# Where the weight tiles of one half stand among those of the other: a condition on the merged lists of an encoder kernel

## What was changed

`merge` gets one more condition. When the next event of the other list is a P, V or O (each takes a weight tile of its own), and the main event at hand is a U event other than the first of its tile, or a D event other than the first of its tile, the other list stops there; it goes on at the next main event that opens a tile. What was due stays due, so the events held back then stand together. An event that opens an up-projection tile counts as such a place also when a down-projection tile is half used at that point (two of its four D events done). The lists that have P, V or O on the other side are three of the merges in `stages`: those with the feed-forward of half 0 of layer 0 (O alone), half 1 of layer 0 and half 0 of layer 1 (in order of time). No instruction's size or number changes.

```diff
+def splits_tile(e):
+
+    return (e[0] == "U" and e[5] > 0) or (e[0] == "D" and e[4] % 4 > 0)
+
+
 def merge(main, other, until=1.0):
 
     out, n, had = [], 0, 0.0
@@ -178,6 +183,8 @@
     due = 0.0
     for e in main:
         while n < len(other) and due + share(other[n]) * each <= had + 1e-9:
+            if other[n][0] in ("P", "V", "O") and splits_tile(e):
+                break
             due += share(other[n]) * each
             out.append(other[n])
             n += 1
```

## The computation

```python
for l in range(DEPTH):                                   # DEPTH = 2
    h = x @ w_in[l]                                      # 1024 x 1792
    aq, ak, av, bq, bk, bv, cx = jnp.split(h, IN_OFFSETS, axis=-1)
    oa = swa_sink_attention(aq, ak, av, a_sink[l], bias_a)        # window of two chunks
    ob = diff_attention(bq, bk, bv, lam, lam_init, ...)           # causal by chunks
    oc = multiscale_pool(cx, c_pool_w[l], c_scale[l])
    mixed = jnp.concatenate([oa, ob, oc], axis=-1) @ w_o[l]       # 1024 x 1024
    x = layer_norm(ALPHA * x + mixed, ln1_g[l], ln1_b[l])
    x = layer_norm(ALPHA * x + conv_gated_mlp(x, w_up[l], conv_w[l], conv_b[l], w_down[l]),
                   ln2_g[l], ln2_b[l])                            # w_up 1024 x 5632, w_down 2816 x 1024
```

## The kernel as it stood

| what | value |
|---|---|
| time, median of 3 runs | 2513.52 us (2509.40 to 2514.54) |
| profiled execution: own time, span | 2517.25 us, 2515.4 us |
| TensorE (PE) matmuls busy | 2373.7 us (94% of the span) |
| GpSimd (POOL) busy | 1743.2 us (69%) |
| VectorE (DVE) busy | 1412.9 us (56%) |
| ScalarE (ACT) busy | 807.0 us (32%) |
| mean granted TensorE clock | 0.975 of full speed |

### One profiled run, no edit

The page is one execution under the profiler, slowest core; times in us unless marked ns, Lnnn a source line. Parts: engine busy times, 40 slices in busy tenths (PEclk is TensorE's granted clock), DMA queues, the critical chain, the costliest instruction groups (busy, mean ns, idle before and its releaser), DMA issues.

```text
span 2515.4 us, 32194 instructions
## 1 busy us (share of the span) xinstructions
PE 2373.7 (94%) x11352; PEld 1966.2 (78%) x11352; DVE 1412.9 (56%) x2947; ACT 807.0 (32%) x1703; POOL 1743.2 (69%) x2884
## 2 busy tenths in 40 slices
PE   8988888999999999989999998999999999999997
PEld 5777766888887877768888787778888877888885
DVE  4347546665665496236666188246666646654346
ACT  1025214554452131125553022025545411222221
POOL 6743465666666898856667789776565668989884
PEclk8999988999999999999999999999999999999998
DMA  7634332333323232433332332433333222333332
GB/s 229 192 116 120 98 92 66 101 94 92 98 76 92 93 104 87 129 101 99 101 101 77 100 109 84 126 101 97 96 101 94 71 92 88 105 118 114 96 101 76
DMA packets 325583, 259.62 MB, mean 103 GB/s; under 512 B 37611, under 2 KB 274479, under 8 KB 325423
## 3 DMA queue, kind: packets, MB, share of 16 engines
q1 hardware_dynamic: 300096, 221.49, 29.2%
q10 hardware_dynamic: 25327, 36.07, 5.0%
HBM read 236.81 MB, written 20.71 MB: 102 GB/s over the span
## 4 chain that ended last, share of the span: by engine, by line
PE 73%; POOL 10%; DVE 9%; DMA 4%; ACT 2%; issue 2%; ACTq 0%; SPq 0%; DVEq 0%
PE psum L832 38%; PE psum L1070 14%; POOL w_lo L811 6%; PE psum L858 6%; PE psum L955 5%; POOL w_hi L809 4%; PE psum L888 3%; PE psum L911 3%; PE psum L942 2%; DVE room L1354 1%; DMA w_raw<-in_w_up 1%; DMA w_raw<-in_w_in 1%; DVE x_res L1687 1%; DVE conv L1463 1%; DMA w_raw<-in_w_o 1%
## 5 line engine op out<-in xcount | busy, mean ns | idle before, releaser
L811 POOL TENSOR_TENSOR w_lo<-w_raw,w_hi 128x256 fp32r<-128x256 f32 x1440 | 1138.4, 791 | 115.1
L809 POOL CAST w_hi<-w_raw 128x256 fp32r<-128x256 f32 x1440 | 674.3, 468 | 629.1 <-DMA w_raw<-in_w_up 349.5
L832 PE MATMUL psum<-x_hi,w_hi 128*128 128x512 f32 x1792 | 729.0, 407 | 32.0 <-POOL w_lo L811 16.9
L832 PE MATMUL psum<-x_hi,w_lo 128*128 128x512 f32 x1792 | 708.9, 396 | 0.0
L832 PE MATMUL psum<-x_lo,w_hi 128*128 128x512 f32 x1792 | 708.8, 396 | 0.0
L1070 PE MATMUL psum<-w_hi,hid 128*128 128x512 f32 x1408 | 443.8, 396 | 11.3 <-DVE x_res L1687 9.3
L832 PEld LDWEIGHTS psum<-x_hi,w_hi 128*128 128x128 f32 x1792 | 343.8, 192 | 111.8 <-POOL w_lo L811 23.1
L832 PEld LDWEIGHTS psum<-x_hi,w_lo 128*128 128x128 f32 x1792 | 342.4, 191 | 75.0
L832 PEld LDWEIGHTS psum<-x_lo,w_hi 128*128 128x128 f32 x1792 | 343.6, 192 | 68.6 <-issue 2.2
L1463 DVE SCALAR_TENSOR_TENSOR conv<-psum,prm_all,conv 128x511 f32<-128x511 f32 x176 | 131.7, 748 | 460.6 <-ACT conv L1271 460.4
L1070 PEld LDWEIGHTS psum<-w_hi,hid 128*128 128x128 f32 x1408 | 262.0, 189 | 66.9 <-DVE x_res L1687 8.9
(11 more groups left out here) (135 smaller groups left out, 2546.4 us busy)
## 6 DMA issues: line engine op xcount, KB each, us to landing
w_raw<-in_w_up SPq DMA_DIRECT2D x176, 512.0 KB, 3.8
w_raw<-in_w_down SPq DMA_DIRECT2D x88, 512.0 KB, 3.7
w_raw<-in_w_in SPq DMA_DIRECT2D x36, 512.0 KB, 4.0
w_raw<-in_w_o SPq DMA_DIRECT2D x32, 512.0 KB, 3.7
qk_scratch<-stage_qk SPq DMA_DIRECT2D x48, 256.0 KB, 3.4
q_stack<-qk_scratch ACTq DMA_DIRECT2D x72, 128.0 KB, 2.5
k_stack<-qk_scratch ACTq DMA_DIRECT2D x36, 256.0 KB, 3.6
w_raw<-in_w_in SPq DMA_DIRECT2D x16, 384.0 KB, 3.4
```

Source lines behind the costliest of these rows:

```text
L809: nc.gpsimd.tensor_copy(w_hi[:, slot, cut], w_raw[:, slot, cut]).then_inc(s["w_high"], 1)
L811: i = nc.gpsimd.tensor_tensor(w_lo[:, slot, cut], w_raw[:, slot, cut], w_hi[:, slot, cut].bitcast(F32), ALU.subtract)
L832: mm = nc.tensor.matmul(o, w, v[:, k, :], start=(k == 0 and w is wh and v is x_hi[h]), stop=(k == KT - 1 and w is wl))
```

## A guess before measuring

The prediction took TensorE, busy for 94% of the span, to bound the kernel. Half of about 26 us winnable, 13 us, less 5 us of new waits made 8 us less: 2505.5 us, in a range from 2494 to 2517.

## On the chip

Change in run time: -0.68%.

The kernel with the change takes 2498.79 us (median of 5 runs, 2495.61 to 2502.72) against 2513.52 us before (5 runs, 2509.40 to 2517.92). The ratio is 0.9932, with a 95% interval from 0.9914 to 0.9950: 14.7 us less by the medians. The ratio comes from all the runs and is not the quotient of the two medians, which is 0.9941; its interval is 13 to 22 us. Run again on another chip it took 2501.34 us against 2522.75 us, a ratio of 0.9917 (0.9899 to 0.9935).

The account below looks back on a forecast made before the run.

Parts of the forecast that it names:

- the term that was mis-sized: TensorE's matmuls after a wait for the split: 0.43 to 0.56 us apart, later about 0.23; a dozen cost about 2.5 us more.
- What was to be won: In the stretches touched, TensorE's waits before tiles and slow matmuls after them: together about 26 us, half of it expected, 13 us.
- The 18 us: The part of TensorE's 25.2 us of waiting for the split, whole run, that was put in the stretches touched.
- the 5.5 us put down to "issue": A TensorE wait listed under "issue" that also comes in front of a tile, so counted as winnable: 5.5 us.
- a limit of the gain: In the weight slots: a down-projection tile still stands half used at one place in three after the change.
- What was to be lost: Projections in groups of two to five: those that hang on evictions or VectorE's pooling windows wait for them, 5 us.
- The way to the other side: In each of two projection stages some five events wait 2 us each for VectorE: 20 us lost, 10 won, 2524 us.

## Review

### Why the prediction was right, and the term that was mis-sized

**The cause.** The kernel became faster by 14.7 us (2513.52 to 2498.79) because projection tiles no longer stand between the uses of a partly used up- or down-projection tile, so that the four weight slots turn over sooner and GpSimd's split of the next tile ends ahead of its use more often. TensorE's waits for the split fell from 25.2 us to 12.2 us. That it is the slots and not the grouping was shown by a kernel with the same rule moved by one event, so that the groups stand inside partly used tiles: its waits for the split were 27.4 us, and it was 0.49% slower than the kernel before (0.32 to 0.65%).

**What was to be won.** I took 18 us of the waits for the split as lying in the stages that the change touches, added the 5.5 us put down to "issue" and 2.5 us of slow matmuls, about 26 us, and expected half, 13 us, because supply and use of tiles stay close in pace. The 18 us were too few: by their times 23.5 of the 25.2 us lie in those stages, and another 1.7 us put down to "issue", at an output projection, were left out. With these the same sum would have given 11.6 us less instead of 8. The waits in front of tiles gave back 17.5 us: 13.0 of the split's, 2.8 and 1.7 of those put down to "issue".

That about half of the waits went was luck, for the reason given is not what divided them. I held all of them to be late releases of a slot. Count as a stall a first matmul of a tile that starts within 0.2 us of the end of its split and over 0.5 us after the matmul before it: 12.4 of 35.6 us before the change stood at splits of 7.0 to 9.1 us, or just behind one, with no pause of GpSimd ahead of them; the longest wait, the 5.5 us that I read as "issue", is one. Of these the change won nothing (15.4 us after it); of the other 23.2 us it won all but 0.4. A split takes 7 to 9 us there, beside VectorE operations that read two tensors in SBUF, while TensorE uses a tile in 5.4 us. With the norms' gain and offset on 8 of 1024 columns these stalls were gone (from 14.4 us to 0.4), whereas also forbidding projection tiles beside a half-used down-projection tile, which I had named as a limit of the gain, left them as they were (15.5 us).

The Trainium skill, page "SBUF — State Buffer", section "Who interferes with whom", says that a VectorE instruction with two SBUF inputs contends with a GpSimd instruction that reads SBUF. The same page of the Trainium skill, section "Summary: rules for kernel authors", says that the second of the two to issue blocks until the first finishes. The trace agrees: a GpSimd cast took 1.39 us when it began in such a sum that had 1.13 us to go, and 0.40 us when it began beside an operation with an input in PSUM.

**What was to be lost.** I put 5 us to new waits of the grouped projections for VectorE. The projections came to stand in groups of one to seven, not two to five. Behind the start (all work up to the first feed-forward matmuls, the same in both kernels) TensorE's idle time fell by 11.1 us (75.4 to 64.3) though the waits in front of tiles fell by 17.5, so 6.4 us came in elsewhere. New or longer waits for VectorE and ScalarE are 5.6 us of it; the largest, 2.9 us, is the output projection's second half of columns waiting for the eviction of the first, which before had up-projection work between them. The term was right, its place only in part: I had named evictions and pooling windows, and no wait for pooling grew.

**The way to the other side.** I gave 2524 us to a case where grouping costs 20 us and the slots give 10. The rule moved by one event, which takes the slots' gain away, was 12.6 us slower than before on its chip, with 7.9 us more of waits for VectorE and ScalarE: the price of grouping is real, some 6 to 8 us by the waits, but the slots gave more.

**The mis-sized term.** I forecast 8 us less and 14.7 came. The step that fell short most is the one on the matmuls that run slowly behind a wait: I counted 2.5 us for a single stall and halved it. Behind the start the same matmuls were busy for 9.0 us less after the change (2043.8 to 2034.8), and TensorE's granted clock stood at the lower of its two levels, 1.2 GHz, for 63.3 us instead of 75.0. Over the whole run, matmuls of 512 columns that start over 0.3 us after the one before them, with TensorE idle for no more than 0.1 us in between, cost 61.6 us over the full pace before and 56.8 us after, 4.8 us of it. The rest was not separated. With the idle time, 11.1 + 9.0 = 20.1 us is what the profiled execution lost behind the start; the start itself took 2.9 us more, with nothing changed in it.

**Which projections.** With the rule for the input projections alone the kernel was 0.49% faster than before (0.30 to 0.68%), with the rule for the output projections alone 0.34% (0.21 to 0.46%). Both carry the gain.

### What to carry to other kernels

In a ring of few buffers, look not at how many there are but at how many turn over: a tile used in parts with other tiles in between takes its buffer out of the ring for all of that time. Count in the order of work how much use lies between a buffer's release and its next use, and compare it with load plus preparation (here 8.4 us undisturbed, against 6.8 us at the worst places before and 10.9 us after). When that is mended and waits remain at the same engine while the preparing engine never idles, the limit is its rate; a further change of order only moves the stall to the next tile.

### What the runs showed of the hardware

GpSimd's cast of 128x256 elements took 0.40 us and its difference 0.73 us alone or beside VectorE operations with an input in PSUM, but 1.39 and 1.59 us when they began beside a VectorE operation on two SBUF tensors of 128x1024 with 1.13 and 1.0 us to go. That a residual's gain and offset, on an engine that is busy for 56% of the span, cost this kernel some 26 us behind the start (33 us in the medians) was not expected; of these, 14 us are stalls of TensorE at a tile whose split had just ended. TensorE's granted clock averaged 0.91 of full speed over the 56 us around the longest stall left after the change, and 1.00 in the same stretch without it. In the stall, with TensorE idle, it fell to its lower level, 1.2 GHz, and stood there for 6.8 us; matmuls behind the wait stood 0.43 us apart instead of 0.227, near the ratio to the upper level, 2.4 GHz.
